# Attention's chunk mask: from a memory set on VectorE to a one-row product on TensorE

### What is the reference?

```python
def block(args):
    qn, qr, i = args
    s = (jnp.einsum('bqhd,bkhd->bhqk', qn, k_nope)
         + jnp.einsum('bqhr,bkr->bhqk', qr, k_rope)).astype(jnp.float32) * scale
    q_chunk = (i * Q_BLOCK + jnp.arange(Q_BLOCK)) // CHUNK
    mask = key_chunk[None, :] <= q_chunk[:, None]
    s = jnp.where(mask[None, None], s, -jnp.inf)
    p = jax.nn.softmax(s, axis=-1).astype(v.dtype)
    return jnp.einsum('bhqk,bkhd->bqhd', p, v)
```

### What does the change do?

The constant becomes minus two to the power 127, which the type fp32r holds exactly. A tile EDGE of 128 by 64 is filled with it once, at the program's start, on VectorE. For each of the 32 score tiles, TensorE adds the constant to the masked corner by a product of one row of ones (ONES, 1 by 64, as the stationary operand) with one row of EDGE (1 by 64), accumulated in the same bank between the third and the fourth product. In the built program this product takes an array tile of 32 rows by 64 columns. VectorE's memory set and drain go. The adjacent products keep all of the array.

```diff
-NEG = -3.0e38
+NEG = -float(2.0 ** 127)
...
+        EDGE = keep("EDGE", [P, CHUNK], FR)
...
             v.memset(KR2[1][0:64, :].bitcast(F32), 0.0)
+            v.memset(EDGE[:].bitcast(F32), NEG)
...
                 dve.wait_ge(s_sc, n + 1)
-                v.memset(bank[2 + n % 3][0:CHUNK, N - CHUNK:N], NEG)
-                v.drain()
                 v.tensor_reduce(MX[:, n:n + 1], bank[2 + n % 3][:, :N], AX.X, ALU.max, negate=True).then_inc(s_mx, 1)
...
                 mm(out, QL[:, h, qs], KH[:, h, :N], start=False, stop=False)
+                mm(bank[2 + n % 3][0:CHUNK, N - CHUNK:N], ONES[0:1, 0:CHUNK].bitcast(FR), EDGE[0:1, :], start=False, stop=False)
                 mm(out, QRS[:, h, qs], KR1[:, :N], start=False, stop=False)
```

### Where does the old version spend its time?

One profiled execution on the slowest core, in us unless ns is written; L12 is line 12 of the kernel. 1 busy time (PEld: TensorE's weight loads), 2 busy tenths in 40 slices (PEclk: granted clock), 3 DMA queues, 4 the chain that ended last, 5 costly groups with the idle time before them and its releaser, 6 DMA issues.

```text
span 1124.9 us, 14999 instructions
## 1 busy us (share of the span) xinstructions
PE 1109.6 (99%) x5738; PEld 917.1 (82%) x5738; DVE 787.3 (70%) x1201; ACT 482.6 (43%) x736; POOL 55.7 (5%) x154
## 2 busy tenths in 40 slices
PE   9999999999999999999999999999999999999997
PEld 6777778888888888888888897888888888888886
DVE  7757848688787787978858875456774467635665
ACT  7556645445324543335452224344442244413443
POOL 1370003000000000000000000000000000000000
PEclk9999999999999999999999999999999999999998
DMA  7221004234243432333277842322223232232222
GB/s 231 90 71 38 28 30 150 76 96 148 94 132 100 136 114 95 138 113 122 91 262 227 254 112 96 113 89 97 95 94 94 99 105 96 81 107 94 94 80 89
DMA packets 63255, 125.69 MB, mean 112 GB/s; under 512 B 21840, under 2 KB 32592, under 8 KB 63184
## 3 DMA queue, kind: packets, MB, share of 16 engines
q1 hardware_dynamic: 62032, 120.54, 33.3%
q0 software_dynamic: 1152, 4.19, 1.0%
HBM read 110.04 MB, written 14.68 MB: 111 GB/s over the span
## 4 chain that ended last, share of the span: by engine, by line
PE 89%; DVE 4%; DMA 2%; ACT 1%; DVEq 1%; issue 1%; SPq 0%; ACTq 0%
PE bank L1597 27%; PE bank L1599 27%; PE bank L1598 27%; PE bank L1973 1%; DVE MX L1122 1%; PE bank L1965 1%; DVE P L1130 1%; DMA RAW<-in_w_wa 1%; PE bank L1893 1%; PE bank L1952 1%; DVEq L1121 1%; ACT WH L520 1%; PE bank L1611 0%; PE bank L1885 0%; PE bank L1827 0%
## 5 line engine op out<-in xcount | busy, mean ns | idle before, releaser
L520 ACT ACTIVATE WH<-RAW 128x1024 fp32r<-128x1024 f32 (+1 forms) x181 | 186.8, 1033 | 368.9 <-PE bank L1599 343.1
L1597 PE MATMUL bank<-GH,WH 128*128 128x512 f32 x816 | 320.6, 393 | 0.3 <-DVE WL L968 0.3
L1599 PE MATMUL bank<-GH,WL 128*128 128x512 f32 x816 | 317.8, 389 | 0.0
L1598 PE MATMUL bank<-GL,WH 128*128 128x512 f32 x816 | 317.5, 389 | 0.0
L905 DVE TENSOR_TENSOR WL<-RAW,WH 128x1024 fp32r<-128x1024 f32 (+1 forms) x179 | 212.9, 1190 | 42.5 <-ACT WH L520 41.8
L1597 PE MATMUL bank<-AH,WH 128*128 128x512 f32 x578 | 228.2, 395 | 2.1 <-DVE WL L905 1.1
L1599 PE MATMUL bank<-AH,WL 128*128 128x512 f32 x578 | 225.1, 390 | 0.0
L1598 PE MATMUL bank<-AL,WH 128*128 128x512 f32 x578 | 225.0, 389 | 0.0
L1597 PEld LDWEIGHTS bank<-GH,WH 128*128 128x128 f32 x816 | 153.2, 188 | 33.2 <-issue 0.9
L1599 PEld LDWEIGHTS bank<-GH,WL 128*128 128x128 f32 x816 | 153.2, 188 | 32.1
L1598 PEld LDWEIGHTS bank<-GL,WH 128*128 128x128 f32 x816 | 153.3, 188 | 31.8 <-issue 0.5
(11 more groups left out here) (286 smaller groups left out, 996.8 us busy)
## 6 DMA issues: line engine op xcount, KB each, us to landing
RAW<-in_w_up SPq DMA_DIRECT2D x88, 512.0 KB, 3.7
RAW<-in_w_dn SPq DMA_DIRECT2D x32, 512.0 KB, 3.7
RAW<-in_w_glu SPq DMA_DIRECT2D x16, 512.0 KB, 3.7
RAW<-in_w_dn SPq DMA_DIRECT2D x16, 384.0 KB, 3.1
RAW<-in_w_wo SPq DMA_DIRECT2D x8, 512.0 KB, 3.6
od_scratch<-OO SPq DMA_DIRECT2D x8, 512.0 KB, 3.5
kd_scratch<-KT SPq DMA_DIRECT2D x8, 512.0 KB, 5.3
O<-od_scratch POOLq DMA_DIRECT2D x8, 512.0 KB, 6.3
```

Of the source, the lines that this page charges most:

```text
L520: act_(WH[b % RH][:, :n], RAW[b % RW][:, :n], ACT.Copy).then_inc(s_hi, 1)
L1597: mm(out, wh, hi_[:, k, :], start=start, stop=False)
L1598: mm(out, wh, lo_[:, k, :], start=False, stop=False)
L1599: return mm(out, wl, hi_[:, k, :], start=False, stop=stop)
```

### How long did it take before?

| | before |
|---|---|
| median of three executions | 1127.26 us |
| the profiled execution, its own time | 1126.78 us |
| its span in the trace | 1124.9 us |
| busy TensorE, VectorE, ScalarE | 1109.6, 787.3, 482.6 us |
| attention's tiles, from the first scores to the last | about 94 to 151 us of the span |

### What did the forecast say?

It took a nearly full TensorE as the bound: 15.3 us of mask products less 5.8 us absorbed gave 9.5 us, so 1126.78 + 9.5 = 1136.3, stated as 1136.0 us; range 1131.0 to 1139.0 us.

### Faster or slower?

New time over old: 1.0055, so slower.

| | before | after |
|---|---|---|
| median, six executions each | 1127.14 us | 1134.89 us |
| lowest and highest | 1126.48, 1130.55 | 1131.26, 1136.11 |
| the profiled execution, its own time | 1126.78 us | 1131.26 us |
| its span | 1124.9 us | 1129.5 us |

The ratio is 1.0055 (95% interval 1.004 to 1.0069): slower by about half a per cent. In five more rounds of both kernels it was 1.0052 (1.0034 to 1.007), with medians of 1134.89 and 1129.19 us.

A forecast was written before the change was run, and what follows sets the result against it.

The forecast's parts named there:

- the chain over VectorE: In the attention before, row maximum, scaling of P and drain lead the waits; read alone, VectorE would be the bound.
- a product costing over 0.18 us loses: In the attention, break-even at 5.8 us over 32 mask products: below 0.18 us each the change gains.
- the chain over TensorE: Sign in the changed profile: the attention's chain of waits should run over TensorE.
- the clock of 1.00: Sign in the changed profile: granted clock 1.00 from 94 to 154 us, in the attention.
- the 0.34 us behind KR: Sign at 512 keys: the product behind KR's should be recorded 0.34 us after it instead of 0.23.
- What TensorE absorbs: In the attention, 4.1 us of waits and 1.7 us of low clock, 5.8 us in all, offset the added work.
- the 1.7 us of low clock: Work TensorE loses in 3.4 us at half speed in the attention, expected back once the gap ahead goes.
- the row kind: Mask product costed as a change to half the array's rows: 0.49 (0.44) us each, 15.3 us in all; chance 0.70.
- the column kind: Mask product costed as a change to half the array's columns: 0.38 (0.33) us each, 11.8 us in all.
- the two 0.15 us of empty time: In the state-space layer, array time taken as empty going into and out of L1973's half-row tile, 0.15 us each.
- The column rival: Mask products in the attention cost as a change of columns: 11.8 - 5.8 = +6.0 us, 1132.8 us; chance 0.15.
- The rival without empty time: Mask products in the attention leave no empty array: 3.0 - 5.8 = -2.8 us, 1124.0 us; chance 0.12.

The follow-up runs named there:

- the experiment with the slowed VectorE: The changed kernel with VectorE's memory set and drain put back, on a tile nobody reads; the attention took 69.57 us against 69.52.
- the column product in fp32r: The changed kernel with the mask product on 128 rows by 64 columns in fp32r; 1128.75 us, ratio 0.9993 to the kernel before.

### Why the prediction came out as it did

- **The bound and the direction: right.** It said that the chain over VectorE misleads, that TensorE's array is nearly full, and that a product costing over 0.18 us loses. After, TensorE never rests in the attention, and the experiment with the slowed VectorE shows that nothing of VectorE's relief is on the path. Of the signs that it named, the chain over TensorE, the clock of 1.00 and the 0.34 us behind KR came; VectorE waited in 20 of the 32 tiles rather than nearly all, and KR came 0.50 us behind QL, not 0.61.
- **What TensorE absorbs: about right in sum.** 5.8 us were expected. Measured: 11.3 us more work for 5.1 to 5.4 us more time, so 5.9 to 6.2 us. But the split was wrong: the 1.7 us of low clock are not a separate gift. Without that stretch the kernel before waits longer instead (TensorE's waits for P and PT are 3.1 and 2.7 us there, against 2.6 and 2.2), and its attention takes only 0.3 us less.
- **The cost of a mask product: the term that was mis-sized.** The prediction took "the row kind", 0.49 us, and 15.3 us in all. Measured are 0.37 us at 512 keys and 11.3 us in all, close to the 11.8 that it had worked out for the column kind. The mechanism behind the number is the rows after all: the column product in fp32r costs 0.10 us and one row by 128 columns 0.42. What failed are the two 0.15 us of empty time read from L1973; one row and 64 rows in fp32r show 0.10 us on the way in. The rows that the prediction used show the slip. From each distance of 0.20 us it subtracted 0.05 for a pass, but these passes load 128 columns each and start further apart even where no tile changes. L1965's 16 start 1.72 / 15 = 0.115 us apart, so into L1973 only 0.20 - 0.115 = 0.09 us are empty. And the last product of XR begins at 614.99 + 1.11 - 0.27 = 615.83 and the first of XI at 615.93, 0.10 us later, so out of L1973 0.20 - 0.10 = 0.10 us are empty. With these two the row kind comes to 0.09 + 0.05 + 0.03 + 0.10 + 0.11 = 0.38 us, the same as the column kind, and as measured.
- **The column rival** was right in its number and wrong in its reason; by the experiments, L1952 shows empty time because it is plain fp32.
- **The rival without empty time** was right about what it described, the whole array: 0.11 us a product. It gained 1.3 to 1.6 us in the attention, not 2.8: the products took 3.5 us instead of 3.0, and of the attention's 62.75 us 58.2 + 3.5 = 61.7 are work, so 1.0 us of waits stayed.
- **The time.** 1136.0 was forecast and 1134.89 measured. The closeness is luck: the attention grew by 5.1 to 5.4 us and not by 9.5. The forecast started from an execution without the stretch at 1.2 GHz in the state-space layer, and the measured median is of six of which most seem to have had it (four took 1134.0 us or more). The profiled one, without it, took 1131.26 us, 4.5 more than the profiled one before; that is nearest to the column kind's 1132.8, to which the prediction gave a chance of 0.15. The text had no term for that spread.

The Trainium skill, TensorEngine Tiling (Array Packing), Key Properties, says that changing the tiling mode drains TensorE. The runs agree for rows and for columns in plain fp32, with 0.10 us empty on the way in; with 64 columns in fp32r between whole-array products they show none.

### What carries over to other kernels?

When the chain of waits runs over one engine, ask what the next one has left before moving work to it: here TensorE had 0.18 us a tile, and the product took 0.35 on average. A small product between large ones should keep all 128 rows, padded with zeros if need be: a stationary operand with 127 rows of zeros cut its cost from 0.37 to 0.11 us here, in fp32r. When you read the empty time at a change from a distance between starts, subtract what the same products cost from start to start where nothing changes. And when runs of one kernel spread by as much as the change is worth, compare the stretch in which the change lies.

### What did the runs show that I had not expected?

- In fp32r, a stationary operand of 64 columns and 128 rows causes no empty time next to one of 128 columns (0.22 us from QL's start to the product's); in plain fp32 it does (0.33 us), though plain fp32 on the whole array doesn't (0.23 us).
- One row or 64 rows of 128 empty the array for the same 0.10 us on the way in: 71.23 and 71.25 us of attention.
- The same wait of TensorE from about 102 to 104 us was followed by a stretch at 1.2 GHz in one execution of the kernel before and not in another.
- A stretch of 6.8 us (in two traces 3.4 us) at 1.2 GHz in the state-space layer comes and goes between executions, and with it up to 4 us of the kernel's time.
